# The final normalisation of all token tiles, moved under the last four experts of a mixture-of-experts kernel

## Chip, cores and metric

One core of a Trainium2 chip runs the kernel. The metric is the device time of one execution in microseconds, lower is better; for the kernel before it is the median of three runs.

## What is computed

One layer of an encoder over 2048 tokens of width 1024 (float32), with a mixer block ahead of the part that matters here:

```python
def rms_norm(x, g):
    xf = x.astype(jnp.float32)
    y = xf * lax.rsqrt(jnp.mean(xf * xf, axis=-1, keepdims=True) + NORM_EPS)
    return (y * g.astype(jnp.float32)).astype(x.dtype)
...
def expert_choice_moe(h, w_router, w1, w3, w2):
    B, L, D = h.shape
    cap = EC_CAPACITY * L // N_EXPERTS
    aff = jax.nn.softmax((h @ w_router).astype(jnp.float32), axis=-1)
    gates, idx = lax.top_k(jnp.swapaxes(aff, 1, 2), cap)
    xin = jax.vmap(lambda hb, ib: hb[ib])(h, idx)
    hid = jax.nn.silu(jnp.einsum('becd,edf->becf', xin, w1)) * jnp.einsum('becd,edf->becf', xin, w3)
    y = jnp.einsum('becf,efd->becd', hid, w2) * gates[..., None].astype(h.dtype)
    return jax.vmap(lambda yb, ib: jnp.zeros((L, D), yb.dtype).at[ib.reshape(-1)].add(yb.reshape(-1, D)))(y, idx)
...
        x = x + merged @ w_out[l]
        h = rms_norm(x, norm2_g[l])
        x = x + expert_choice_moe(h, w_router[l], w1[l], w3[l], w2[l])
    return rms_norm(x, final_g)
```

Each of the 16 experts picks its own 256 tokens. A token can be picked by several experts or by none, and the final RMSNorm needs the sum over all of them.

## The kernel before

The token rows x lie in DRAM as `acc` (acc_scratch), 16 tiles of 128 rows x 1024; the normalised rows h are beside them (h_scratch). Products run in three float32r passes over a high and a low part of each operand (`product`, lines 750 to 752).

**An expert** is 24 weight blocks of 128x1024 float32 (512 KB): 16 blocks of w1 and w3, alternating, then 8 of w2. SP loads them in order into a ring of four (`load_block`, L473): block n waits until `w_lo` of block n-4 is done. ScalarE copies a block to `w_hi` (`split_hi`, L1086), VectorE subtracts it for `w_lo` (`split_lo`, L1373), both three blocks ahead of TensorE (`AHEAD`). A block of w1 or w3 is 24 matmuls of 256 columns, a pair of blocks gives one of eight parts of the hidden layer; ScalarE's silu and VectorE's `hid` follow. A block of w2 is 12 matmuls of 512 columns. In between stand the next expert's things: `one_hot` on VectorE (L1631), the list of its tokens as 32 small matmuls (`make_list`, L922), read as row indices by `read_list`, a gather of its 256 rows by GpSimd (POOL) (L708), and four groups of transposes (`turn`, L933). The loop runs for all 16 experts alike, so in expert 15 this is done for a list that nobody uses.

**Output of an expert:** VectorE scales the w2 products with the gate into `y_t` (L1692, after each half), and POOL adds its two halves of 128 rows to `acc` with accumulating indirect DMAs (L723), the second after the first has landed; the order of the experts' sums in `acc` is kept by the semaphore `scattered`.

**The end:** all engines meet at `phase_end`, POOL by a drain (L728). Then `vector_last` and its partners normalise `acc` tile by tile: SP loads a tile into one of five `f_in` buffers (L507), ScalarE squares and sums it (L1253), VectorE makes the mean (L1705), ScalarE the root (L1256), VectorE the reciprocal (L1710) and the scaled tile in one of two `f_out` buffers (L1713), and POOL stores it (L699).

Of the kernel before, what the change touches and what calls it, by code (L numbers as in the profile page):

```python
# [21 lines left out]
I32 = mybir.dt.int32  # L22
# [13 lines left out]
LAST_IN, LAST_OUT = 5, 2  # L36
# [95 lines left out]
def layout(nc):  # L132
# [121 lines left out]
    b.ids = put("ids", [TILES, 2])  # L254
    b.g2_row = put("g2_row", [D])
# [53 lines left out]
    b.f_stat = put("f_stat", [2, 8])  # L309
# [3 lines left out]
def semaphores(nc):  # L313
# [151 lines left out]
def sync_program(nc, sp, b, s, d, t, out):  # L465
# [189 lines left out]
def pool_merge(pool, b, s, d, t, out):  # L655
# [39 lines left out]
    pool_experts(pool, b, s, d)  # L695

    for n in range(TILES):
        pool.wait_ge(s.f_ready, n + 1)
        pool.dma_start(out[n * P:(n + 1) * P, :], b.f_out[:, n % LAST_OUT]).then_inc(s.f_out[n % LAST_OUT], 16)  # L699
    for q in s.f_out:  # L700
        pool.wait_ge(q, 16 * TILES // LAST_OUT)

def pool_experts(pool, b, s, d):
# [9 lines left out]
    with pool.Fori(0, E) as i:  # L714
# [201 lines left out]
def tensor_experts(pe, b, s, main, blocks, take_block, product, next_main):  # L916
# [23 lines left out]
    with repeat(pe, E, [(main, 12), (blocks, MOE_BLOCKS)]) as i:  # L940
        pe.wait_ge(s.xin_ready, i * 4 + 4)
        for j in range(8):
# [273 lines left out]
def scalar_experts(act, b, s, split_hi, his, done):  # L1216
# [11 lines left out]
    with repeat(act, E, [(his, MOE_BLOCKS), (done, MOE_BLOCKS), (main, 12)]) as i:  # L1228
        start = main.value()
        for j in range(8):  # L1230
            split_hi()
            act.wait_ge(s.block_done, done.step())
            if j >= 1:
                act.wait_ge(s.main_free, start + j)
                act.activation(b.hid_hi[:, j - 1, :], b.hid[:, (j - 1) % 2, :], ACT.Copy).then_inc(s.hid_hi_done, 1)
            split_hi()
            act.wait_ge(s.block_done, done.step())
            act.activation(b.silu[:, j % 2, :], b.main[(main.n + j) % 4][:, 0:CAP], ACT.Silu).then_inc(s.silu_ready, 1)
        for j in range(8):
            split_hi()  # L1240
# [7 lines left out]
    act.drain().then_inc(s.phase_end, 1)
    for n in range(TILES):
        act.wait_ge(s.f_in[n % LAST_IN], 16 * (n // LAST_IN + 1))  # L1250
        if n >= 1:
            act.wait_ge(s.f_ssq, n)
        act.activation(b.f_square, b.f_in[:, n % LAST_IN], ACT.Square, accum_out=b.f_stat[:, n % 2, 0:1]).then_inc(s.f_ssq, 1)  # L1253
        if n >= 1:
            act.wait_ge(s.f_ms, n)
# [719 lines left out]
```

## Time and profile before

| | us |
|---|---|
| median of 3 runs | 3823.04 |
| lowest and highest | 3819.65, 3826.83 |
| span of the profiled execution | 3824.8 |
| mean granted clock of TensorE | 0.909 of full speed |
| TensorE, weight loads, VectorE, ScalarE, GpSimd busy | 86%, 70%, 49%, 37%, 7% |

The span goes from the first to the last instruction of one profiled execution, and the times of the rows are counted from its start; the profile lists no other time for that execution, and its span lies within the runs. Busy times are averages over stages that differ, so stretches are read one by one. A PE row is a matmul, PEld a weight load, DVE VectorE, ACT ScalarE, POOL GpSimd, SP SyncE.

### The profile page before, as it was taken

The page shows a single profiled execution, that of the slowest core. Times are in us where ns is not written, and L with a number is a line of the kernel's source. Part 1 is how long each engine was busy: PE and PEld are TensorE (multiplying, and loading weights), DVE is VectorE, ACT ScalarE, POOL GpSimd, SP SyncE. Part 2 cuts the span into 40 slices and gives each one's busy share as a digit, 9 for nine tenths or more (in the row PEclk, how much of TensorE's full clock was granted, in tenths as well). Part 3 has the DMA queues.
Part 4 walks back from the last instruction along what each step waited for, and adds up shares of the span by engine and source line. Part 5 has one row for each costly group of instructions (what it writes and reads, how often), then busy time and mean ns, then how long its engine had stood idle before and what let it go on. Part 6 is the DMA issues. An engine that isn't in the chain of part 4 may idle for free.

```text
span 3824.8 us, 50515 instructions
## 1 busy us (share of the span) xinstructions
PE 3271.0 (86%) x17194; PEld 2664.9 (70%) x17194; DVE 1869.1 (49%) x2689; ACT 1415.2 (37%) x2046; POOL 268.9 (7%) x388
## 2 busy tenths in 40 slices
PE   4568888989678699899999997728999999999991
PEld 1357777777322578788787786717999999999990
DVE  6236555565212243434434334365666666666663
ACT  3343333333134032322323323703544445444442
POOL 1100000000100000100100001000100000000001
PEclk9879999999679599999999999558999999999995
DMA  3652323232476442432523423504666666666666
GB/s 132 243 182 88 122 87 117 91 113 91 136 220 192 170 165 94 148 128 94 182 94 124 152 95 127 196 7 149 210 213 197 212 211 197 214 208 197 214 208 203
DMA packets 160577, 594.85 MB, mean 156 GB/s; under 512 B 18702, under 2 KB 19150, under 8 KB 155134
## 3 DMA queue, kind: packets, MB, share of 16 engines
q1 hardware_dynamic: 114640, 408.29, 32.0%
q0 software_dynamic: 45840, 185.29, 15.2%
q8 instruction: 58, 0.95, 0.1%
q14 instruction: 39, 0.32, 0.0%
HBM read 493.89 MB, written 101.72 MB: 156 GB/s over the span
## 4 chain that ended last, share of the span: by engine, by line
PE 72%; DMA 9%; DVE 7%; issue 6%; ACT 3%; POOL 1%; POOLq 1%; SPq 0%; DVEq 0%; ACTq 0%
PE psum L750 21%; PE psum L752 21%; PE psum L751 21%; DMA fft_c<-in_fft_tables_dram 2%; PE psum L1070 1%; DMA piece<-br_scratch 1%; DMA hT_scratch<-h_stage 1%; PE psum L1050 1%; PE psum L1058 1%; PE psum L1064 1%; DMA out_dram<-f_out 1%; PE psum L933 1%; ACT w_hi L1086 1%; DMA decay<-in_decay_dram 1%; PE psum L1027 1%
## 5 line engine op out<-in xcount | busy, mean ns | idle before, releaser
L1373 DVE TENSOR_TENSOR w_lo<-w_raw,w_hi 128x1024 fp32r<-128x1024 f32 x667 | 815.3, 1224 | 712.5 <-ACT w_hi L1086 704.9
L1086 ACT ACTIVATE w_hi<-w_raw 128x1024 fp32r<-128x1024 f32 x667 | 702.0, 1053 | 402.3 <-PE psum L752 375.7
L750 PE MATMUL psum<-h_lo,w_hi 128*128 128x512 f32 x1408 | 566.8, 403 | 66.9 <-DVE h_lo L1473 35.6
L750 PE MATMUL psum<-xin_lo,w_hi 128*128 128x256 f32 x2048 | 581.2, 284 | 1.6 <-DVE xin_lo L1649 1.6
L752 PE MATMUL psum<-xin_hi,w_lo 128*128 128x256 f32 x2048 | 580.8, 284 | 0.0
L751 PE MATMUL psum<-xin_hi,w_hi 128*128 128x256 f32 x2048 | 578.1, 282 | 0.0
L751 PE MATMUL psum<-h_hi,w_hi 128*128 128x512 f32 x1408 | 562.9, 400 | 0.0
L752 PE MATMUL psum<-h_hi,w_lo 128*128 128x512 f32 x1408 | 562.1, 399 | 0.0
L750 PEld LDWEIGHTS psum<-xin_lo,w_hi 128*128 128x128 f32 x2048 | 387.9, 189 | 2.7 <-issue 2.0
L751 PEld LDWEIGHTS psum<-xin_hi,w_hi 128*128 128x128 f32 x2048 | 387.8, 189 | 0.6
L752 PEld LDWEIGHTS psum<-xin_hi,w_lo 128*128 128x128 f32 x2048 | 386.7, 189 | 0.0
L750 PEld LDWEIGHTS psum<-h_lo,w_hi 128*128 128x128 f32 x1408 | 269.5, 191 | 132.4 <-DVE h_lo L1473 36.6
L752 PEld LDWEIGHTS psum<-h_hi,w_lo 128*128 128x128 f32 x1408 | 268.5, 191 | 65.6
L751 PEld LDWEIGHTS psum<-h_hi,w_hi 128*128 128x128 f32 x1408 | 269.0, 191 | 62.5
L1287 ACT ACTIVATE sig<-psum,cols 128x512 f32<-128x512 f32 x96 | 66.2, 689 | 382.9 <-PE psum L752 382.8
L750 PE MATMUL psum<-w_lo,hid_hi 128*128 128x512 f32 x512 | 207.3, 405 | 0.0
L752 PE MATMUL psum<-w_hi,hid_lo 128*128 128x512 f32 x512 | 202.3, 395 | 0.0
L751 PE MATMUL psum<-w_hi,hid_hi 128*128 128x512 f32 x512 | 201.9, 394 | 0.0
L752 PE MATMUL psum<-br_hi,w_lo 128*128 128x512 f32 x384 | 151.7, 395 | 0.0
L750 PE MATMUL psum<-br_lo,w_hi 128*128 128x512 f32 x384 | 151.7, 395 | 0.0
L751 PE MATMUL psum<-br_hi,w_hi 128*128 128x512 f32 x384 | 151.7, 395 | 0.0
L1813 DVE TENSOR_TENSOR fft_y<-psum,fft_h 128x512 f32<-128x512 f32 x64 | 44.2, 691 | 218.1 <-ACT fft_h L1342 203.2
(300 smaller groups left out, 4499.2 us busy)
## 6 DMA issues: line engine op xcount, KB each, us to landing
w_raw<-in_moe_blocks_dram SPq DMA_DIRECT2D x384, 512.0 KB, 3.5
w_raw<-in_p_blocks_dram SPq DMA_DIRECT2D x260, 512.0 KB, 3.3
piece<-br_scratch POOLq DMA_DIRECT2D x30, 512.0 KB, 5.9
hT_scratch<-h_stage POOLq DMA_DIRECT2D x5, 2048.0 KB, 13.6
h_raw<-hT_scratch POOLq DMA_DIRECT2D x20, 512.0 KB, 6.2
piece<-hT_scratch POOLq DMA_DIRECT2D x20, 512.0 KB, 9.0
x_in<-in_x_dram POOLq DMA_DIRECT2D x16, 512.0 KB, 5.2
decay<-in_decay_dram POOLq DMA_DIRECT2D x8, 1024.0 KB, 9.4
```

Of the source, the lines that this page charges most:

```text
L750: pe.matmul(o, a[0], c[1], start=first, stop=False)
L751: pe.matmul(o, a[0], c[0], start=False, stop=False)
L752: return pe.matmul(o, a[1], c[0], start=False, stop=last)
L933: mm = pe.transpose(b.turned[:, k * P:(k + 1) * P], b.gathered[:, h, (4 * half + k) * P:(4 * half + k + 1) * P], b.ident)
L1027: mm = pe.matmul(b.aux[j % 2][:, 0:E], b.h2_turned[:, j % 2, k, :], b.w_router[:, k, :], start=k == 0, stop=k == KT - 1)
L1050: pe.matmul(next_main(), b.dft_u[0:F1], b.u_in[0:F1, g % 2, t2 % 4 * HYW:(t2 % 4 + 1) * HYW], start=True, stop=True).then_inc(s.main_full, 1)
L1058: pe.matmul(next_aux(), b.fft_c[0:F1, h, j % 4, 0:P], b.fft_in[0:F1, h, j % 4, :], start=True, stop=True).then_inc(s.aux_full, 1)
L1064: pe.matmul(m[0:F1], b.fft_c[:, k // 4, k % 4, P:P + F1], b.fft_y[:, k % 2, :], start=True, stop=True).then_inc(s.main_full, 1)
L1086: act.activation(b.whi[slot], b.raw[slot], ACT.Copy).then_inc(s.hi_ready, 1)
L1287: act.activation(b.sig[:, aux.n % 4, :], b.main[main.n % 4], ACT.Sigmoid, bias=b.cols[:, col:col + 1]).then_inc(s.main_free, 1)
L1373: dve.tensor_tensor(b.wlo[slot], b.raw[slot], b.whi[slot].bitcast(F32), ALU.subtract).then_inc(s.w_ready, 1)
L1813: dve.tensor_tensor(b.fft_y[:, j % 2, :], b.aux[(aux.n - 1) % 2], b.fft_h[:, j % 2, :], ALU.mult).then_inc(s.aux_free, 1)
```

## The change

The last four experts (`LATE = 4`: 12 to 15) are written out instead of looped over, on TensorE, ScalarE, VectorE, SP and POOL. The final pass becomes 24 pieces of work instead of 16 tiles (`PASS_TILES`).

- Pieces 0 to 15 are the 16 tiles of `acc` as they are after expert 11. SP loads them between weight blocks (`load_at`), after the scatters of expert 11; ScalarE squares them (`square_at`), roots and reciprocals are taken in batches (`BATCHES`), VectorE scales them (`finish_at`) and POOL stores them. The numbers are weight blocks counted from the start of expert 12, 24 per expert. The scatters of expert 12 wait until all tiles have been loaded.
- Pieces 16 to 23 are the rows of experts 12, 13, 14 and 15, 128 each, fetched from `acc` by the experts' own indices (`idx_late`), normalised and written over the earlier result by index (`store_rows`). 16 to 19 are fetched after the scatters of expert 13, 20 to 23 after those of expert 14.
- Expert 15 does not scatter: its y is added to pieces 22 and 23 in SBUF, and these are normalised and stored after its last product.
- Expert 15 leaves out one_hot, list, gather and turns of a next expert, and SP loads no blocks after the last.
- `f_in` has eight buffers instead of five, `f_out` still two; `y_late` is a second y buffer.

```diff
...
 RT = 8
-LAST_IN, LAST_OUT = 5, 2
+LATE = 4
+PASS_TILES = TILES + 2 * LATE
+LAST_IN, LAST_OUT = 8, 2
+
+
+def load_at(n):
+    return 9 + 3 * n
+
+
+def square_at(n):
+    return 8 + 3 * n if n < TILES else 72 + n - TILES if n < 20 else 84 + n - 20
+
+
+BATCHES = [(0, 4, 18), (4, 8, 30), (8, 12, 42), (12, 16, 54), (16, 20, 76), (20, 22, 88)]
+
+
+def fetched(n):
+    return 16 * E + 32 * ((n - TILES) // 4 + 1)
+
+
+def finish_at(n):
+    return 19 + 3 * n if n < TILES else 77 + n - TILES if n < 20 else 89 + n - 20
 BITS = 30
 GRP, HEADS = 4, 4
 HYW = 512
...
+    b.f_ms = put("f_ms", [PASS_TILES])
+    b.f_root = put("f_root", [PASS_TILES])
+    b.f_scale = put("f_scale", [PASS_TILES])
+    b.gate_late = put("gate_late", [LATE, 2])
+    b.idx_late = put("idx_late", [LATE, 2], I32)
+    at[0] = late_at
     b.gf_row = put("gf_row", [D])
-    b.f_in = put("f_in", [LAST_IN, D])
...
     for buffer, name in ((b.iota, "iota"), (b.ones_f, "ones"), (b.lower_f, "lower"), (b.ids, "ids")):
         sp.dma_start(buffer, t["t_" + name]).then_inc(s.choice_in, 16)
-    with repeat(sp, E, [(loads, MOE_BLOCKS)]) as i:
+    with repeat(sp, E - LATE, [(loads, MOE_BLOCKS)]) as i:
         for j in range(RING, MOE_BLOCKS + RING):
             load_block(t["moe_blocks"][bass.ds(i * MOE_BLOCKS + j, 1)].rearrange("o p c -> p (o c)"))
-
-    sp.wait_ge(s.phase_end, 20)
     sp.dma_start(b.gf_row, t["gf_row"]).then_inc(s.gf_in, 16)
-    for n in range(TILES):
...
-        sp.dma_start(b.f_in[:, n % LAST_IN], d.acc[n * P:(n + 1) * P, :]).then_inc(s.f_in[n % LAST_IN], 16)
+    for at in range(RING, LATE * MOE_BLOCKS):
+        load_block(t["moe_blocks"][(E - LATE) * MOE_BLOCKS + at])
+        for n in range(TILES):
+            if load_at(n) == at:
+                if n == 0:
+                    sp.wait_ge(s.scattered, 32 * (E - LATE))
+                if n >= LAST_IN:
+                    sp.wait_ge(s.f_ready, n - LAST_IN + 1)
+                sp.dma_start(b.f_in[:, n % LAST_IN], d.acc[n * P:(n + 1) * P, :]).then_inc(s.rows_in[n % LAST_IN], 16)
     for n, q in enumerate(s.raw):
-        sp.wait_ge(q, 16 * (8 + NCH * (P1_BLOCKS + P3_BLOCKS) + E * MOE_BLOCKS + RING) // RING)
+        sp.wait_ge(q, 16 * (8 + NCH * (P1_BLOCKS + P3_BLOCKS) + E * MOE_BLOCKS) // RING)
...
-    pool.wait_ge(s.scattered, 32 * E)
+
+    def gather_next(e):
+        pool_wait(pool, s, s.idx_ready, e + 2)
+        pool_wait(pool, s, s.turned_full, e * 4 + 4)
+        gather()
+
+    def scatter(e, h):
+        pool_wait(pool, s, s.scattered, e * 32 + 16 * h)
+        pool_wait(pool, s, s.main_free, e * 12 + (free + 11 + h))
+        pool.indirect_dma_start(out=d.acc, out_offset=bass.IndirectOffsetOnAxis(ap=b.idx_late[:, e - (E - LATE), h:h + 1], axis=0),
+                                in_=[b.y_late, b.y_t][e % 2][:, h], in_offset=None, compute_op=ALU.add).then_inc(s.scattered, 16)
+
+    def store(n):
+        pool_wait(pool, s, s.f_ready, n + 1)
+        pool.dma_start(out[n * P:(n + 1) * P, :], b.f_out[:, n % LAST_OUT]).then_inc(s.f_out[n % LAST_OUT], 16)
+
+    def fetch_rows(n):
+        at = (n - TILES) // 2, n % 2
+        pool_wait(pool, s, s.f_ready, n - LAST_IN + 1)
+        pool_wait(pool, s, s.now_ready, E - LATE + at[0] + 1)
+        pool.indirect_dma_start(out=b.f_in[:, n % LAST_IN], out_offset=None, in_=d.acc,
+                                in_offset=bass.IndirectOffsetOnAxis(ap=b.idx_late[:, at[0], at[1]:at[1] + 1], axis=0)).then_inc(s.gathered[n % 2], 16)
+
+    def store_rows(n):
+        at = (n - TILES) // 2, n % 2
+        pool_wait(pool, s, s.f_ready, n + 1)
+        for q in range(2):
+            pool_wait(pool, s, s.f_out[q], 16 * (n // 2))
+        pool.indirect_dma_start(out=out, out_offset=bass.IndirectOffsetOnAxis(ap=b.idx_late[:, at[0], at[1]:at[1] + 1], axis=0),
+                                in_=b.f_out[:, n % LAST_OUT], in_offset=None).then_inc(s.f_out[n % LAST_OUT], 16)
+
+    e = E - LATE
+    gather_next(e)
+    for n in range(0, 6):
+        store(n)
+    gather_next(e + 1)
+    for n in range(6, 12):
+        store(n)
+    for q in s.rows_in:
+        pool_wait(pool, s, q, 32 + 32)
+    scatter(e, 0)
+    store(12)
+    scatter(e, 1)
+    gather_next(e + 2)
+    store(13)
+    scatter(e + 1, 0)
+    store(14)
+    scatter(e + 1, 1)
+    store(15)
+    pool_wait(pool, s, s.scattered, 32 * (e + 2))
+    for n in range(16, 20):
+        fetch_rows(n)
     for q in s.gathered:
-        pool.wait_ge(q, 16 * (E + 1))
-    pool.drain().then_inc(s.phase_end, 1)
+        pool_wait(pool, s, q, fetched(17))
+    scatter(e + 2, 0)
+    scatter(e + 2, 1)
+    pool_wait(pool, s, s.scattered, 32 * (e + 3))
+    for n in range(20, 24):
+        fetch_rows(n)
+    for n in range(16, 24):
+        store_rows(n)
+    for q in s.gathered:
+        pool.wait_ge(q, fetched(PASS_TILES - 1))
+    for q in s.f_out:
+        pool.wait_ge(q, 16 * PASS_TILES // LAST_OUT)
 
 
...
+    def expert(e, more):
+        pe.wait_ge(s.xin_ready, e * 4 + 4)
...
-            if j == 4:
-                make_list(i + 1)
+            if j == 4 and more:
+                make_list(e + 1)
...
+                if not half and more:
+                    turn(j, e + 1)
+
+    with repeat(pe, E - LATE, [(main, 12), (blocks, MOE_BLOCKS)]) as i:
+        expert(i, True)
+    for e in range(E - LATE, E):
+        expert(e, e < E - 1)
...
+    def root(a, e, k):
+        act.wait_ge(s.f_ms, k + 1)
+        act.activation(b.f_root[:, a:e], b.f_ms[:, a:e], ACT.Sqrt).then_inc(s.f_sqrt, 1)
+
+    def square(n):
+        if n < TILES:
+            act.wait_ge(s.rows_in[n % LAST_IN], 32 + 16 * (n // LAST_IN + 1))
+        else:
+            act.wait_ge(s.gathered[n % 2], fetched(n))
+        if n >= 1:
+            act.wait_ge(s.f_ssq, n)
+        act.activation(b.f_square, b.f_in[:, n % LAST_IN], ACT.Square, accum_out=b.f_ssq[:, n:n + 1]).then_inc(s.f_ssq, 1)
+
+    def last_pass(at):
+        for n in range(PASS_TILES - 2):
+            if square_at(n) == at:
+                square(n)
+        for k, (first, end, when) in enumerate(BATCHES):
+            if when == at:
+                root(first, end, k)
+
+    def expert(i, late):
...
+            if late != LATE - 1 or j < 8 - AHEAD:
+                split_hi()
             act.wait_ge(s.block_done, done.step())
...
+
+    with repeat(act, E - LATE, [(his, MOE_BLOCKS), (done, MOE_BLOCKS), (main, 12)]) as i:
+        expert(i, None)
+    for late in range(LATE):
+        expert(E - LATE + late, late)
+    for n in range(PASS_TILES - 2, PASS_TILES):
+        act.wait_ge(s.main_free, main.value(n - PASS_TILES + 1))
+        square(n)
+    root(PASS_TILES - 2, PASS_TILES, len(BATCHES))
...
-    with repeat(dve, E, [(los, MOE_BLOCKS), (blocks, MOE_BLOCKS), (main, 12), (link, 5)]) as i:
+    def mean_square(a, e):
+        dve.wait_ge(s.f_ssq, e)
+        dve.tensor_scalar(b.f_ms[:, a:e], b.f_ssq[:, a:e], 1.0 / D, 1e-6, ALU.mult, ALU.add).then_inc(s.f_ms, 1)
+
+    def scale(a, e, k):
+        dve.wait_ge(s.f_sqrt, k + 1)
+        done(dve.reciprocal(b.f_scale[:, a:e], b.f_root[:, a:e]))
+
+    def finish(n):
+        if n >= LAST_OUT:
+            dve.wait_ge(s.f_out[n % LAST_OUT], 16 * (n // LAST_OUT))
+        dve.scalar_tensor_tensor(out=b.f_out[:, n % LAST_OUT], in0=b.f_in[:, n % LAST_IN], scalar=b.f_scale[:, n:n + 1], in1=b.gf_row,
+                                 op0=ALU.mult, op1=ALU.mult).then_inc(s.f_ready, 1)
+
+    def last_pass(at):
+        for k, (first, end, when) in enumerate(BATCHES):
+            if when == at:
+                mean_square(first, end)
+            if when + 1 == at:
+                scale(first, end, k)
+        for n in range(PASS_TILES - 2):
+            if finish_at(n) == at:
+                finish(n)
+
...
-            if j == 0:
+            if j == 0 and more:
                 one_hot(i + 1)
...
+                if late is None:
+                    dve.wait_ge(s.scattered, i * 32)
+                done(dve.tensor_copy(b.gate_now if late is None else b.gate_late[:, late], b.gate_next))
...
+            if j == 5 and more:
                 read_list(i + 1)
+            if late is not None:
+                last_pass(at + 2 * j)
...
+            if late is not None:
+                last_pass(at + 2 * j + 1)
...
+            gate = b.gate_now if late is None else b.gate_late[:, late]
+            if late and half == 0 and more:
+                dve.wait_ge(s.scattered, 32 * (E - LATE + late - 1))
             for h in range(2):
-                dve.tensor_scalar(b.y_t[:, h, half * CH:(half + 1) * CH], b.main[main.n % 4], b.gate_now[:, h:h + 1], None, ALU.mult
-                                  ).then_inc(s.main_free, 1)
+                cols = slice(half * CH, (half + 1) * CH)
+                if more:
+                    y = b.y_late if late in (0, 2) else b.y_t
+                    dve.tensor_scalar(y[:, h, cols], b.main[main.n % 4], gate[:, h:h + 1], None, ALU.mult).then_inc(s.main_free, 1)
+                else:
+                    slot = (PASS_TILES - 2 + h) % LAST_IN
+                    dve.wait_ge(s.gathered[h], fetched(PASS_TILES - 2 + h))
+                    dve.scalar_tensor_tensor(out=b.f_in[:, slot, cols], in0=b.main[main.n % 4], scalar=gate[:, h:h + 1], in1=b.f_in[:, slot, cols],
+                                             op0=ALU.mult, op1=ALU.add).then_inc(s.main_free, 1)
                 main.step()
...
+    for late in range(LATE):
+        expert(E - LATE + late, late)
+    mean_square(PASS_TILES - 2, PASS_TILES)
+    scale(PASS_TILES - 2, PASS_TILES, len(BATCHES))
+    finish(PASS_TILES - 2)
+    finish(PASS_TILES - 1)
...
```

## Rows read from the trace of the kernel before

**Rows 1.** The page: its first line.

```profile
span 3824.8 us, 50515 instructions
```

**Rows 2.** Stretches: length, busy us (instructions) per engine, clock, DMA share, GB/s.

```profile
2606.90:2677.80 70.90, 70.90 (x525) 66.34 (x525) 44.61 (x55) 32.50 (x45) 1.96 (x2) 0.99 0.56 186
3599.50:3670.40 70.90, 70.90 (x530) 66.33 (x529) 46.16 (x57) 34.64 (x47) 5.41 (x4) 1.00 0.65 207
3740.40:3824.80 84.40, 0.01 (x1) 0.00 (x0) 24.38 (x50) 22.47 (x49) 11.81 (x18) 0.53 0.69 218
3775.00:3810.00 35.00, 0.00 (x0) 0.00 (x0) 13.85 (x28) 13.31 (x29) 4.91 (x10) 0.50 0.97 305
```

**Rows 3.** The chain that ended last, from 3700 us: start, us, what.

```profile
3719.07 0.44 PE psum L933 x4
...
3742.04 6.12 DMA acc_scratch<-y_t,idx_now
...
3749.14 6.30 DMA acc_scratch<-y_t,idx_now
3755.47 6.75 POOLq L728
...
3773.09 5.00 DMA out_dram<-f_out
...
3820.09 0.53 POOL out_dram L699
```

**Rows 4.** Groups, 3740 us to the end: busy us, mean ns, idle before.

```profile
L1713 DVE SCALAR_TENSOR_TENSOR f_out<-f_in,f_stat,gf_row 128x1024 f32<-128x1024 f32 x16 | 20.5, 1284 | 25.8 <-DMA out_dram<-f_out 25.6
L1253 ACT ACTIVATE f_square<-f_in 128x1024 f32<-128x1024 f32 x16 | 16.9, 1055 | 35.8 <-DMA f_in<-acc_scratch 35.7
...
L1256 ACT ACTIVATE f_stat<-f_stat 128x1 f32<-128x1 f32 x15 | 3.0, 199 | 17.2 <-DVE f_stat L1705 17.2
L1253 ACT ACTIVATION_READ_ACCUMULATOR f_square<-f_in 128x1 f32 x16 | 3.0, 186 | 0.0
L1710 DVE RECIPROCAL f_stat<-f_stat 128x1 f32<-128x1 f32 x16 | 2.5, 154 | 1.4 <-ACT f_stat L1256 1.4
...
L1692 DVE TENSOR_SCALAR y_t<-psum,gate_now 128x512 f32<-128x512 f32 x2 | 1.4, 748 | 0.4 <-PE psum L752 0.4
L1256 ACT ACT_TABLE_LOAD x1 | 1.3, 1283 | 0.0
```

**Rows 5.** TensorE's timeline around the list matmuls of an expert.

```profile
3556.30 0.96 PE L922 MATMUL psum<-values,onehot 128*128 x32
3557.12 0.36 PE L750 MATMUL psum<-xin_lo,w_hi 128*128 128x256 f32 x1
```

**Rows 6.** Timelines of VectorE and ScalarE at the start of expert 15.

```profile
3673.51 4.42 DVE L1631 TENSOR_TENSOR onehot<-iota,place 128x4096 bf16<-128x4096 f32 x1
...
3680.84 1.23 DVE L1373 TENSOR_TENSOR w_lo<-w_raw,w_hi 128x1024 fp32r<-128x1024 f32 x1
...
3688.70 1.06 ACT L1086 ACTIVATE w_hi<-w_raw 128x1024 fp32r<-128x1024 f32 x1 [1.50 <-DMA w_raw<-in_moe_blocks_dram]
```

**Rows 7.** DMA queues in one expert: packets, MB, share of 16 engines.

```profile
q1 hardware_dynamic: 3460, 12.60, 51.1%
q0 software_dynamic: 576, 2.10, 13.9%
```

**Rows 8.** Scatters, weight loads, gathers: POOL's time, and times to landing.

```profile
L723 POOL DMA_INDIRECT acc_scratch<-y_t,idx_now x30: 1597/1711/2334, 2678.8 to 3678.3; - x30
...
DMA to landing us min/median/max: 6.1/8.0/10.6
...
DMA to landing us min/median/max: 3.1/3.4/8.6
...
3704.89 1.01 POOL L708 DMA_INDIRECT gathered<-h_scratch,idx_next  x1 [24.38 <-issue]
...
gathered<-h_scratch,idx_next POOLq DMA_INDIRECT x34, 5.3
```

More of the change, by code:

```diff
@@ L254, in layout @@
     b.ids = put("ids", [TILES, 2])
+    late_at = at[0]
     b.g2_row = put("g2_row", [D])
@@ L694, in pool_merge, with pool_experts @@
     pool.sem_inc(s.h2_stored, 1)
[L695 to L704, printed above, removed]
+    pool_experts(pool, b, s, d, out)
+def pool_experts(pool, b, s, d, out):
     def gather():
@@ L713, in pool_experts @@
     free = FREE3 + 32 * NCH
-    with pool.Fori(0, E) as i:
+    with pool.Fori(0, E - LATE) as i:
         pool_wait(pool, s, s.idx_ready, i + 2)
@@ L1227, in scalar_experts @@
         input_hi(q, 0)
-    with repeat(act, E, [(his, MOE_BLOCKS), (done, MOE_BLOCKS), (main, 12)]) as i:
+    def root(a, e, k):
[17 more added lines that the diff above has]
+    def expert(i, late):
         start = main.value()
+        blocks = -1 if late is None else MOE_BLOCKS * late
         for j in range(8):
@@ L1244, in scalar_experts @@
                 act.activation(b.hid_hi[:, 7, :], b.hid[:, 1, :], ACT.Copy).then_inc(s.hid_hi_done, 1)
-            if j < 4:
+            if j < 4 and late != LATE - 1:
                 input_hi(j, i + 1)
+            if late is not None:
+                last_pass(blocks + 16 + j)
         main.step(12)
[L1248 to L1255, printed above, removed]
-            act.activation(b.f_stat[:, (n - 1) % 2, 2:3], b.f_stat[:, (n - 1) % 2, 1:2], ACT.Sqrt).then_inc(s.f_sqrt, 1)
-    act.wait_ge(s.f_ms, TILES)
-    act.activation(b.f_stat[:, 1, 2:3], b.f_stat[:, 1, 1:2], ACT.Sqrt).then_inc(s.f_sqrt, 1)
+    with repeat(act, E - LATE, [(his, MOE_BLOCKS), (done, MOE_BLOCKS), (main, 12)]) as i:
[6 more added lines that the diff above has]
+    root(PASS_TILES - 2, PASS_TILES, len(BATCHES))
 def scalar_merge(act, b, s, split_hi, his, done):
@@ L1673, in vector_experts @@
                 hidden_lo(j - 1, i)
-            if j == 5:
+            if j == 5 and more:
                 read_list(i + 1)
+            if late is not None:
+                last_pass(at + 2 * j)
             split_lo()
@@ L1682, in vector_experts @@
             main.step()
+            if late is not None:
+                last_pass(at + 2 * j + 1)
         for half in range(2):
             for j in range(4):
-                split_lo()
+                if more or 4 * half + j < 8 - AHEAD:
+                    split_lo()
                 dve.wait_ge(s.block_done, blocks.step())
@@ L1689, in vector_experts @@
                         hidden_lo(7, i)
[L1690 to L1693 removed]
+                    if more:
+                        input_lo(j, i + 1)
+                if late is not None:
+                    last_pass(at + 16 + 4 * half + j)
+            gate = b.gate_now if late is None else b.gate_late[:, late]
@@ L1694, in vector_experts @@
                 main.step()
-    dve.drain().then_inc(s.phase_end, 1)
-def vector_last(dve, b, s, done):
+    with repeat(dve, E - LATE, [(los, MOE_BLOCKS), (blocks, MOE_BLOCKS), (main, 12), (link, 5)]) as i:
+        expert(i, None)
     dve.wait_ge(s.gf_in, 16)
-    for n in range(TILES + 1):
-        if n < TILES:
-            r = b.f_stat[:, n % 2]
-            dve.wait_ge(s.f_ssq, n + 1)
-            dve.tensor_scalar(r[:, 1:2], r[:, 0:1], 1.0 / D, 1e-6, ALU.mult, ALU.add).then_inc(s.f_ms, 1)
-        if n >= 1:
-            m = n - 1
-            r = b.f_stat[:, m % 2]
-            dve.wait_ge(s.f_sqrt, m + 1)
-            done(dve.reciprocal(r[:, 3:4], r[:, 2:3]))
-            if m >= LAST_OUT:
-                dve.wait_ge(s.f_out[m % LAST_OUT], 16 * (m // LAST_OUT))
-            dve.scalar_tensor_tensor(out=b.f_out[:, m % LAST_OUT], in0=b.f_in[:, m % LAST_IN], scalar=r[:, 3:4], in1=b.gf_row, op0=ALU.mult, op1=ALU.mult
-                                     ).then_inc(s.f_ready, 1)
+    for late in range(LATE):
+        expert(E - LATE + late, late)
```

37 lines of the change are left out of this document (15 added, 22 removed).

## Prediction, on record before the changed kernel ran

> **What bounds the kernel now.** I first read the span and its division by stretches [rows 1, 2]. Between 2606.9 us and 3740.4 us the sixteen experts run, each 70.9 us long, and TensorE is busy for all 70.90 us of it at a granted clock of 1.00, the 2.4 GHz level (the first pass 0.99). Sixteen times that fills the stage, so inside it no transfer and no other engine sets the time. VectorE works 46.2 us of the 70.9, ScalarE 34.6, and the DMA engines are 65% busy at 207 GB/s. After 3740.4 us TensorE does nothing: 84.4 us, 2.2% of the span, in which the two last scatters and the final normalisation run alone.
>
> Second, the chain that ended last, at its end [rows 3]: two scatters one behind the other (6.12 and 6.30 us), 6.75 us at the POOL drain, then sixteen turns of load, square, scale and store. The turns do not run at the speed of any engine: from the first of 16 stores at 3773.09 us to the last at 3820.09 us it is 3.1 us per tile, two per 6.3 us, because f_out has two buffers and a store takes 5 us to land. VectorE's scaling of a tile takes 1.28 us and ScalarE's square 1.06 + 0.19 us [rows 4], so both have room for it elsewhere.
>
> **The change part by part.** The sum starts from the profiled span, 3824.8 us. That is 1.8 us above the median of the three runs, 3823.04, and inside their range; the page gives no separate time for what lies around this span, so I carry 1.8 us over as a constant.
>
> *Removed: the tail*, 84.4 us [rows 2]. Base: 3740.4 us.
>
> *Removed in expert 15: the work for an expert that does not exist.* No list and no turns: the 32 list matmuls take 0.82 us (3556.30 to 3557.12) [rows 5], a group of four transposes 0.44 us [rows 3], four of them 1.76. TensorE is full, so all 2.6 us come off. Four weight loads of 512 KB, a one-hot of 4.42 us on VectorE [rows 6] and a gather go too; they were hidden and give only room.
>
> *Added: a new tail.* Counted from the last matmul's end:
> - The first add of y into a fetched row tile, 128x512 out of PSUM, replaces a y_t of 0.75 us [rows 4]: +0.8. The second is hidden behind the first square.
> - Two squares at 1.25 us with their accumulator reads: +3.35.
> - Root 0.20, reciprocal 0.15 [rows 4], a mean square as small as the reciprocal, and three hand-offs of about 0.05: +4.0. The root needs no table load, since the root of batch (20, 22) came before and nothing but squares and copies stood between.
> - Two scalings at 1.28: +5.3 and +6.6.
> - Two stores by index. Before shows no such store without accumulation. POOL spends 1.0 us on a gather and 1.7 on a scatter [rows 8], so the second is issued between +6.9 and +7.4. Landing is bounded below by the last plain store, 3820.09 to the end of the span, 4.7 us, and above by an accumulating scatter under load, 8.0 us [rows 3, 8]. A row gather, 5.3 us [rows 8], moves the same 128 rows of 4 KB without accumulation; I take that: about +12.4, bounds +11.6 and +15.4.
>
> *Moved under experts 12 to 15, priced at nothing while covered.* VectorE gets 22 scalings, 28 us over four experts; from 46.2 us an expert rises to at most 55 of 70.9. ScalarE gets 22 squares (27.5 us) and six switches to the root's table and back, 34.6 to about 46 us. Both are far from 70.9. The scaling on top of a one-hot [rows 6] delays a w_lo by 1.3 us, and weights stand three blocks (8.6 us of TensorE) ahead. Without this cover each would cost its own length.
>
> *The SP queue.* f_in of tile 0 stands behind load_block(9) of expert 12 and waits until both scatters of expert 11 have landed; load_block(10) and all later ones are queued behind it. The wait comes in place of that for w_lo of block 6, which in expert 15 of before ends 12.6 us after its start at 3669.5 us [rows 6]. The second scatter is issued 8.7 us after the last expert's end [rows 3] and lands 6.1 to 10.6 us later [rows 8], so SP goes on at 15 to 19.3 us. With f_in and two weight loads in flight, 7 us of landing (loads of the block bunch after the one-hot landed in 3.1 to 8.6 us [rows 8]) and 2.3 us for hi and lo, block 10 is ready at 25 to 29; TensorE wants it at 10 x 2.9 = 29 (70.9 us over 24 blocks is 2.95, a w1 or w3 block a little less). That is 0, at worst 1 us. The profile shows the same place tight already: ScalarE waited 1.5 us for a weight block there [rows 6].
>
> *DMA throughput.* In the dense stretch, some 28 blocks (83 us) with loads and stores of the pass together, one tile pair (1.05 MB) goes per three blocks (8.86 us), 118 GB/s; weights are 12.6 MB per expert, 178 GB/s; gathers 15 [rows 7]. That is 311 GB/s. The scatters of experts 12 and 13 wait until after it. The sustained rate that the old tail shows is 305 GB/s at a DMA share of 0.97 [rows 2]. If that were the ceiling, 2% of 83 us, 1.6 us, would come out late; if it was only as much as two buffers let out, 0. The Trainium skill ("DMA: Bandwidth & Descriptors", Where 436 GB/s comes from) puts the limit per core of HBM to SBUF traffic at about 358 GB/s, both cores of a pair active; by that figure 311 fits and this term is 0. The 35 us at 305 GB/s are the densest stretch that I read in before, so the trace does not decide it.
>
> *POOL's queue in expert 15.* store_rows(16) stands behind four fetches, which wait for both scatters of expert 14: landed about 15 to 19 us in, four fetches at 1.3 us, first row store at 21 to 25, landed at 27 to 31. VectorE meets finish(18) at about 23.6 us and stops for f_out: 3.4 to 7 us. Queued behind it are finish(19) and w_lo of blocks 11 and 12, which TensorE wants at 31.7 and 34.6. In the good case w_lo 11 ends at 29.5 and w_lo 12 at 32.3, in the bad one both are about 1.5 us late. So 0 to 2 us.
>
> All stalls together: 0 to 5 us; I take 1, as in most rows the cover holds.
>
> **Sum:** 3824.8 - 84.4 - 2.6 + 12.4 + 1.0 = 3751.2 us of span, less 1.8 is 3749.4 us, 73.6 us (1.9%) faster. Its own bounds: 3824.8 - 84.4 - 2.6 + 11.6 - 1.8 = 3747.6, and with 15.4 and 5 us 3756.4; with the runs' own scatter 3744 to 3758.
>
> **Rivals.**
> *Late queues.* The chain scatter, fetch, store of rows in expert 15 slips by a block or more, because every step is an indirect DMA under load. In its favour: accumulating scatters took up to 10.6 us among weight loads [rows 8], and VectorE stops in program order. Against: the margin is counted above in microseconds and fails by few. Each extra landing of 3 us behind finish(18) passes through to TensorE; two or three slips, or a slow last store, give 6 to 20 us: 3756 to 3770.
>
> *Weights starved through the pass, or by the code.* If loads of the pass and weights together came through at 265 GB/s, the stretch of 83 us would need 83 x 311/265 = 97.5, 14 us more; with the stores behind it up to 30: 3763 to 3785. Against: 305 GB/s was reached. Loads from SP and stores from POOL share that rate in the tail. By the Trainium skill ("DMA: Bandwidth & Descriptors", Issuing engines are not separate DMA queues) transfers of all issuing engines interleave on the same 16 DMA engines, so POOL's stores do take from SP's weights; the tail's rate is that of both together and does not speak against it. The four experts written out also make TensorE read new code instead of its loop; the first pass through the loop body, new code as well, took no longer than the others (70.90 us busy in 70.90) [rows 2].
>
> *Slower than before.* TensorE runs at full clock because it never pauses; in the old tail its granted clock is 0.50, the 1.2 GHz level [rows 2]. If weights came late block after block, the clock could fall, and an expert's 68 us of matmuls would take twice as long. The 73.6 us gained are gone after 1.1 of the four experts at the low level: 3823 us and up. It needs gaps all through the pass; nothing above gives more than single ones.
>
> *The tail isn't shortened.* The row stores depend on expert 15's list, fetched 40 us before its end, so I see no way for this beyond the first rival.
>
> **How the numbers follow.** Forecast 0.73 (3744 to 3758); late queues 0.16; starved 0.07; slower 0.03; the remaining 0.01 for a time under 3744. The range reaches from 3744 into the first rival, to 3762, which leaves out less than 0.2. A change within 0.2% (7.6 us) is about what a measurement can't tell from none; all cases but the slower one and the far end of the starved lie beyond it: faster 0.96, same 0.01, slower 0.03.
>
> **What would show it.** Right: the last matmul ends near 3738 us on a span of 3751, with TensorE busy in every stretch of experts 12 to 15 at clock 1.00; after it about 12.4 us, of which the last row store is over 5; no table load there; expert 15 about 68.3 us long; VectorE idle 3 to 7 us in expert 15 behind a landing of out_dram. Wrong: w_lo or w_hi waiting for w_raw with TensorE idle behind them around block 10 of expert 12 or block 11 of expert 15; a granted clock under 1.00; a row store that lands in over 8 us.

## The result: 1.55% faster, 14 us short of the forecast

The changed kernel took 3763.16 us (median of 4 runs, 3760.14 to 3767.36) against 3822.7 us for the kernel before on the same chip; the ratio is 0.9845, 95% interval 0.9831 to 0.9859. The gain is 59.5 us where 73.6 were forecast, and the time lies 1.2 us above the upper end of the range.

The page of the changed kernel: span, TensorE busy and granted clock in 40 slices, DMA share.

```profile
span 3765.8 us, 49635 instructions
...
PE   4568888888678879999999999654999999999997
...
PEclk9879999999769689999999999656999999999998
DMA  3652323232376452442432523511666666667885
```

Stretches of the changed kernel (columns as in [rows 2]): experts 12, 13 and 14, then expert 15, then the tail.

```profile
3457.00:3528.00 71.00, 71.00 (x531) 66.42 (x530) 48.51 (x61) 39.12 (x59) 7.23 (x6) 1.00 0.79 262
3528.00:3599.00 71.00, 71.00 (x531) 66.43 (x530) 55.34 (x69) 45.99 (x67) 7.00 (x10) 1.00 0.85 315
3599.00:3670.00 71.00, 71.00 (x531) 66.44 (x531) 53.03 (x66) 39.08 (x53) 17.89 (x16) 1.00 0.90 294
3668.50:3748.60 80.10, 70.13 (x481) 65.37 (x479) 41.48 (x53) 37.28 (x54) 13.64 (x12) 0.94 0.65 221
3748.60:3765.80 17.20, 0.00 (x0) 0.00 (x0) 4.23 (x6) 2.50 (x5) 1.96 (x2) 0.58 0.15 61
```

TensorE is full through experts 12 to 14 (71.00 of 71.00 us at clock 1.00), while the DMA rate rises from 207 GB/s [rows 2] to 262, 315 and 294. The pass itself is therefore hidden. Expert 15 lasts 80.1 us with TensorE busy for 70.1 of them at clock 0.94, and the tail 17.2 us where it was 84.4. Those two stretches hold all of the miss. TensorE's timeline and VectorE's in expert 15:

```profile
3699.97 0.28 PE L835 MATMUL psum<-xin_hi,w_lo 128*128 128x256 f32 x1
3710.20 0.58 PE L833 MATMUL psum<-xin_lo,w_hi 128*128 128x256 f32 x1 [9.94 <-DVE w_lo L1487]
3710.57 0.42 PE L834 MATMUL psum<-xin_hi,w_hi 128*128 128x256 f32 x1
3710.79 0.42 PE L835 MATMUL psum<-xin_hi,w_lo 128*128 128x256 f32 x1
```

```profile
3693.64 0.42 DVE L1822 TENSOR_TENSOR hid<-psum,silu 128x256 f32<-128x256 f32 x1
3707.72 1.28 DVE L1783 SCALAR_TENSOR_TENSOR f_out<-f_in,f_scale,gf_row 128x1024 f32<-128x1024 f32 x1 [13.66 <-DMA out_dram<-f_out,idx_late]
3708.92 1.22 DVE L1487 TENSOR_TENSOR w_lo<-w_raw,w_hi 128x1024 fp32r<-128x1024 f32 x1
```

A single gap of 9.94 us stands before block 11 of expert 15, and TensorE waited for VectorE's w_lo. VectorE itself had been idle for 13.66 us for a landing of `out_dram`: it stood at finish(18). After the gap the matmuls of 256 columns start 0.22 us apart instead of 0.12; from 3710.2 to 3713.6 us the granted clock is 0.50, the 1.2 GHz level, then it is back near 1.00. Without a gap expert 15 takes 68.6 us (the first experiment below), so the low clock cost 80.1 - 9.9 - 68.6 = 1.6 us more.

What VectorE waited for is to be read in POOL's timeline, and beside it the times to landing of late scatters (L756) and fetches (L767) of that kernel:

```profile
3616.41 1.64 POOL L756 DMA_INDIRECT acc_scratch<-y_late,idx_late  x1 [1.11 <-DVE hid L1822]
...
3650.19 2.63 POOL L756 DMA_INDIRECT acc_scratch<-y_t,idx_late  x1 [7.96 <-DMA acc_scratch<-y_t,idx_late]
...
3661.49 1.00 POOL L767 DMA_INDIRECT f_in<-acc_scratch,idx_late  x1 [8.06 <-issue]
...
3665.30 0.99 POOL L767 DMA_INDIRECT f_in<-acc_scratch,idx_late  x1 [0.31 <-issue]
3677.16 1.61 POOL L756 DMA_INDIRECT acc_scratch<-y_late,idx_late  x1 [10.87 <-issue]
3686.18 2.42 POOL L756 DMA_INDIRECT acc_scratch<-y_late,idx_late  x1 [7.41 <-DMA acc_scratch<-y_late,idx_late]
3696.32 1.00 POOL L767 DMA_INDIRECT f_in<-acc_scratch,idx_late  x1 [7.71 <-issue]
...
3701.39 0.98 POOL L775 DMA_INDIRECT out_dram<-f_out,idx_late  x1 [0.31 <-issue]
```

```profile
L756 POOL DMA_INDIRECT acc_scratch<-y_late,idx_late x4: 1613/2032/2599, 3616.4 to 3686.2; - x4
...
DMA to landing us min/median/max: 6.5/9.5/12.4
...
L767 POOL DMA_INDIRECT f_in<-acc_scratch,idx_late x8: 937/963/1005, 3661.5 to 3700.1; - x8
...
DMA to landing us min/median/max: 4.1/6.8/10.8
```

Expert 15 starts at 3668.5 us. Its predecessor's y is ready then, yet the first scatter goes out at 3677.16, 8.7 us in, because it waits for the fetches of pieces 16 to 19, the last of which was issued at 3665.30 and took 10.8 us to land. The second goes out at 3686.18, the fetches of 20 to 23 from 3696.32 on, and the row store of piece 16 at 3701.39, 32.9 us in; it lands at 3707.7.

The tail, by the timelines of POOL, VectorE and ScalarE, and the DMA traffic of 3748 to 3766 us in 40 slices of 0.45 us:

```profile
3748.80 1.41 DVE L1849 SCALAR_TENSOR_TENSOR f_in<-psum,gate_late,f_in 128x512 f32<-128x512 f32 x2 [8.26 <-PE psum L835]
3749.82 1.06 ACT L1326 ACTIVATE f_square<-f_in 128x1024 f32<-128x1024 f32 x1 [11.23 <-DVE f_in L1849]
...
3751.08 1.06 ACT L1326 ACTIVATE f_square<-f_in 128x1024 f32<-128x1024 f32 x1
...
3752.91 2.48 DVE L1783 SCALAR_TENSOR_TENSOR f_out<-f_in,f_scale,gf_row 128x1024 f32<-128x1024 f32 x2
3755.20 1.01 POOL L775 DMA_INDIRECT out_dram<-f_out,idx_late  x1 [16.28 <-DVE f_out L1783]
3756.51 0.95 POOL L775 DMA_INDIRECT out_dram<-f_out,idx_late  x1 [0.30 <-issue]
```

```profile
DMA  0000000000000000000599799600000000000000
GB/s 0 0 0 0 0 0 0 0 0 0 0 0 0 0 0 0 0 0 0 228 419 382 273 373 410 246 0 0 0 0 0 0 0 0 0 0 0 0 0 0
```

Up to the issue of the last store it is 7.9 us (forecast 6.9 to 7.4). The last bytes move in the 26th slice, up to about 3759.6 us. From there to the end of the span at 3765.8 us no row shows work, about 6 us.

### The profile page after: what moved, and what is told of

The parts are those of the page before. It is cut to its first block, busy times and chain, and to the rows that moved or that the text cites. A ratio compares the mean times of both kernels' runs of the same rounds, so it can differ in the third digit from the quotient of the medians.

```text
span 3765.8 us, 49635 instructions
## 1 busy us (share of the span) xinstructions
PE 3265.9 (87%) x17145; PEld 2660.5 (71%) x17146; DVE 1862.4 (49%) x2666; ACT 1416.5 (38%) x2048; POOL 283.1 (8%) x400
## 4 chain that ended last, share of the span: by engine, by line
PE 71%; DMA 10%; DVE 7%; issue 7%; ACT 4%; POOL 1%; POOLq 0%; SPq 0%; DVEq 0%; ACTq 0%
PE psum L833 21%; PE psum L835 21%; PE psum L834 21%; DMA fft_c<-in_fft_tables_dram 2%; PE psum L1157 1%; DMA hT_scratch<-h_stage 1%; DMA piece<-br_scratch 1%; PE psum L1137 1%; PE psum L1145 1%; PE psum L1151 1%; PE psum L1016 1%; ACT w_hi L1173 1%; DMA decay<-in_decay_dram 1%; DMA acc_scratch<-y_late,idx_late 1%; DMA acc_scratch<-y_t,idx_late 1%
## 5 line engine op out<-in xcount | busy, mean ns | idle before, releaser
L833 PE MATMUL psum<-xin_lo,w_hi 128*128 128x256 f32 x2048 | 582.2, 284 | 11.5 <-DVE w_lo L1487 9.9
## 6 DMA issues: line engine op xcount, KB each, us to landing
hT_scratch<-h_stage POOLq DMA_DIRECT2D x5, 2048.0 KB, 13.7
```

Of the source, the lines that this page charges most:

```text
L833: pe.matmul(o, a[0], c[1], start=first, stop=False)
```

## Experiments

The part ahead of the experts, which no edit touches, ends at another time in each profile: the first expert matmul starts between 2594.7 and 2610.4 us. So each profile is read in two pieces: **stage**, from that matmul to the end of the last one, and **tail**, from there to the end of the span. Each ratio is against the kernel before on the same chip. The intervals of the edited kernels overlap, so their medians do not rank them; stage and tail do, and each of these is read from one execution. Kernels with the same end of program have tails of 16.9 to 17.6 us, and the three with the same schedule in expert 15 and full stores have gaps of 7.3 to 9.9 us: a smaller difference between two such kernels says little.

| kernel | stage | gaps of TensorE | tail | median, ratio to before |
|---|---|---|---|---|
| before | 1136.3 | 0 | 84.4 | 3822.7 |
| changed | 1145.1 | 9.9 | 17.2 | 3763.16, 0.9845 (0.9831 to 0.9859) |
| later scalings | 1133.6 | 0 | 17.2 | 3753.0, 0.9818 (0.9796 to 0.9841) |
| four f_out | 1133.6 | 0 | 17.6 | 3752.61, 0.9818 (0.9802 to 0.9835) |
| stores first | 1137.8 | 2.7 | 16.9 | 3751.74, 0.9813 (0.9796 to 0.9829) |
| drain ahead | 1143.6 | 7.3 | 12.1 | 3756.39, 0.9834 (0.9814 to 0.9853) |
| last two direct | 1143.5 | 8.0 | 16.6 | one run, 3768.6 |
| thin stores | 1141.3 | 5.7 | 17.2 | one run, 3757.17 |
| later, drain | 1137.2 | 2.0 | 12.2 | 3748.0, 0.9791 (0.9775 to 0.9807) |
| later, drain, half squares | 1134.0 | 0.3 | 11.2 | 3751.03, 0.9806 (0.9790 to 0.9822) |
| four f_out, early drain | 1133.5 | 0 | 15.6 | one run, 3745.32 |
| four f_out, drain, half squares | 1133.8 | 0 | 11.3 | 3746.93, 0.9802 (0.9788 to 0.9816) |

**Later scalings.**

```diff
-    return 19 + 3 * n if n < TILES else 77 + n - TILES if n < 20 else 89 + n - 20
+    return 19 + 3 * n if n < TILES else 82 + n - TILES if n < 20 else 89 + n - 20
```

> Edit: the scalings of pieces 16 to 19 stand five weight blocks later in VectorE's program (82 to 85 instead of 77 to 80), nothing else. Theory A (VectorE stops in program order for an f_out buffer, behind it wait w_lo of blocks 11 and following): the 9.9 us gap of TensorE and the 1.8 us of low clock behind it are gone, span about 3754, time about 3751.5. Theory B (weights or indirect DMAs of expert 15 come too slowly in themselves): the gap stays or moves, time 3760 to 3763.

Measured: the gap is gone, expert 15 runs at clock 1.00, and the stage is 11.5 us shorter: 9.9 of the gap and 1.6 of the low clock behind it. VectorE still waited 3.4 us for a buffer, unseen by TensorE. Expert 15 and the tail of this kernel:

```profile
3668.70:3737.30 68.60, 68.60 (x482) 64.00 (x480) 41.56 (x53) 37.40 (x54) 14.02 (x12) 1.00 0.74 251
3737.30:3754.50 17.20, 0.02 (x1) 0.00 (x0) 4.22 (x6) 2.50 (x5) 1.97 (x2) 0.62 0.15 61
```

**Four f_out buffers.**

```diff
-LAST_IN, LAST_OUT = 8, 2
+LAST_IN, LAST_OUT = 8, 4
...
-        for q in range(2):
-            pool_wait(pool, s, s.f_out[q], 16 * (n // 2))
+        for q in range(LAST_OUT):
+            pool_wait(pool, s, s.f_out[q], 16 * ((n // 2 * 2 - q + LAST_OUT - 1) // LAST_OUT))
```

> Edit: four f_out buffers instead of two, all places as they are. Theory A: scaling 18 and 19 find a free buffer, so the gap is gone as in the run with the later scalings, time about 3751.5. Theory B: unchanged, about 3763. If the stores instead of the buffers held the end, the tail would shrink too; I expect it unchanged at about 17 us.

Measured: no gap, the same stage, the tail as before the edit. Here all of POOL's queue is as late as in the changed kernel (store of piece 16 issued 33 us into expert 15), and it costs nothing, since nobody in front of the weights waits for it. Both edits together settle theory A against B: the weights came in time, and the late row store cost TensorE time only because VectorE waited for its buffer ahead of the next w_lo.

**Stores of 16 and 17 first.**

```diff
+    store_rows(16)
+    store_rows(17)
     pool_wait(pool, s, s.scattered, 32 * (e + 3))
     for n in range(20, 24):
         fetch_rows(n)
-    for n in range(16, 24):
+    for n in range(18, 24):
         store_rows(n)
```

> Edit: POOL stores pieces 16 and 17 before it waits for the second scatter of expert 14 and before the four fetches, instead of after them. Theory A with the queue order as the cause of the late buffer: the store of 16 is issued at about 3690 instead of 3701 and lands near 3697, VectorE waits 3 us instead of 13.7, TensorE's gap is 0 to 1 us, time 3751 to 3753. If the slow landing among other transfers and not the order made it late, half of the gap or more stays: 3757 or more.

Measured: VectorE waits 4.6 us instead of 13.7, TensorE 2.7 instead of 9.9. VectorE's timeline:

```profile
3697.45 1.28 DVE L1785 SCALAR_TENSOR_TENSOR f_out<-f_in,f_scale,gf_row 128x1024 f32<-128x1024 f32 x1 [4.63 <-DMA out_dram<-f_out,idx_late]
3698.65 1.22 DVE L1489 TENSOR_TENSOR w_lo<-w_raw,w_hi 128x1024 fp32r<-128x1024 f32 x1
```

The order in POOL's queue made most of TensorE's gap; the rest is that the store, issued at 3689.4 us, lands 8 us later, with the second scatter still in flight. I expected a gap of 0 to 1 us.

**A drain ahead of the last two stores.**

```diff
-    for n in range(16, 24):
+    for n in range(16, 22):
+        store_rows(n)
+    pool.drain()
+    for n in range(22, 24):
         store_rows(n)
```

> Edit: a POOL drain ahead of the last two row stores, in a stretch of 16 us in which POOL waits anyway. After the last store has landed (about 3760 us) the span of the changed kernel goes on for 5.9 us, before the change 1.8. 
Measured: the tail falls from 17.2 to 12.1 us. The drain in the middle, in its own view, and the tail of this kernel:

```profile
L808 POOLq DRAIN  x1: 7987/7987/7987, 3729.9 to 3729.9; - x1
...
3740.80:3752.90 12.10, 0.00 (x0) 0.00 (x0) 4.23 (x6) 2.50 (x5) 1.96 (x2) 0.67 0.22 87
```

The drain takes 8.0 us while POOL would only wait, and the end of the program is 5.1 us shorter. So part of the end can be paid earlier, as theory C has it. The bytes of the last store stop about 1 us before the end of the span here and about 6 in the changed kernel; in the kernel before, where the drain of L728 (6.75 us) stood ahead of the final pass [rows 3], it is about 2. No row shows a drain at the end of the program: that the end contains one is inferred from these three. Of the 6.8 us between the two medians 1.5 lie in the stage, where the gap happened to be 7.3 us, so the drain is priced by the tail alone.

**Last two stores direct.** The last two pieces go to rows 0 to 255 by plain DMAs, so this kernel leaves out the final rows of expert 15's tokens.

```diff
+        pool.dma_start(out[(n - 22) * P:(n - 21) * P, :], b.f_out[:, n % LAST_OUT]).then_inc(s.f_out[n % LAST_OUT], 16)
```

> Edit: the last two pieces are stored by plain DMAs to rows 0 to 255 instead of by index (so the rows of expert 15 are not updated in the output); nothing else. Counted from the last matmul's end the changed kernel's tail is 17.2 us. 
Measured: tail 16.6 us, 0.6 less, which is within the spread of such tails; the bytes again stop about 6 us before the end. Theory D asked for 11 us and falls.

**Thin stores.** This kernel leaves out 7/8 of the columns of the plain tile stores.

```diff
-        pool.dma_start(out[n * P:(n + 1) * P, :], b.f_out[:, n % LAST_OUT]).then_inc(s.f_out[n % LAST_OUT], 16)
+        pool.dma_start(out[n * P:(n + 1) * P, 0:128], b.f_out[:, n % LAST_OUT, 0:128]).then_inc(s.f_out[n % LAST_OUT], 16)
```

> Edit: the 16 plain tile stores carry only columns 0 to 127 of 1024 (7/8 of that part of the output is left out); every wait and instruction stays. Theory E (the scatters and fetches of experts 12 to 14 were slow because the pass's stores and the weights shared the DMA engines): the median landing of the six late scatters falls from 9.5 us to 8 or less, expert 14's first scatter, 8.7 us after the start of expert 15 in the changed kernel, is issued at 5 or less, and TensorE's gap of 9.9 us shrinks to 5 or less. Theory F (the scatters take that long beside the weight loads alone, and only the number of steps in POOL's queue counts): landings 9 us or more, gap 8 us or more.

Measured: in between. POOL's timeline:

```profile
3654.41 1.42 POOL L767 DMA_INDIRECT f_in<-acc_scratch,idx_late  x1 [0.30 <-issue]
3663.96 2.36 POOL L756 DMA_INDIRECT acc_scratch<-y_late,idx_late  x1 [8.14 <-DVE y_late L1845]
3673.85 2.19 POOL L756 DMA_INDIRECT acc_scratch<-y_late,idx_late  x1 [7.53 <-DMA acc_scratch<-y_late,idx_late]
3683.51 1.69 POOL L767 DMA_INDIRECT f_in<-acc_scratch,idx_late  x1 [7.48 <-DVE f_out L1783]
...
3689.89 0.98 POOL L775 DMA_INDIRECT out_dram<-f_out,idx_late  x1 [0.31 <-issue]
```

Expert 15 starts at 3662.1 us here, so its predecessor's first scatter goes out 1.9 us in instead of 8.7: the traffic of the stores had made POOL's chain late by the start of expert 15. The median landing of the scatters is 8.7 us instead of 9.5 (I had asked for 8 or less), and a gap of 5.7 us stays, since in expert 15 the two scatters take 8 to 9 us each in both kernels. Three kernels with this schedule and full stores had gaps of 9.9, 7.3 and 8.0 us, so by this one run the stores' traffic makes 2 to 4 us of the gap; the rest is put down to the serial chain of scatter, scatter, four fetches, store.

**Both remedies together.** The edits of the later scalings and of the drain.

> Edit: both the later scalings of pieces 16 to 19 and the drain ahead of the last two stores. If the two effects are independent: expert stage 1133.6 us as with the later scalings alone, tail 12.1 us as with the drain alone, together 16.6 us less than the changed kernel, time about 3746.5. If the drain collides with the later stores of pieces 20 and 21, the tail stays over 13 us.

Measured: the tail is 12.2 us as expected, but a gap of 2.0 us is back, in the w2 blocks: with two buffers finish(18), at block 84 now, waited 7.0 us for the store of 16, where it had been 3.4 us in the first experiment. The later place only just suffices.

**Half squares.** On top of it, ScalarE squares columns 0 to 511 of pieces 22 and 23 under the second half of expert 15 into `f_half`; the tail squares the rest, and VectorE adds both:

```diff
+    dve.scalar_tensor_tensor(out=b.f_ms[:, PASS_TILES - 2:PASS_TILES], in0=b.f_ssq[:, PASS_TILES - 2:PASS_TILES], scalar=D * 1e-6,
+                             in1=b.f_half, op0=ALU.add, op1=ALU.add).then_inc(s.f_ms, 1)
```

> Edit: the former, and the squares of pieces 22 and 23 are split: their first 512 columns, complete after the first half of expert 15, are squared under the second half; the tail squares only the other 512. Two squares of 1.28 us become two of about 0.75: tail 1.0 us shorter than with the drain, about 11.1 us, stage unchanged at 1133.6; time about 3745.5, hardly to be told from the former by the runs, to be seen in the trace.

Measured: tail 11.2, stage 1134.0 with a gap of 0.3. The runs do not tell it from the former, as expected.

**Four buffers with an early drain.** The drain stands behind the gather of expert 12.

> Edit: four f_out buffers and a POOL drain 200 us before the end, after the gather of expert 12 (some 70 indirect DMAs of the loop lie before it, 14 and the 24 plain and indirect stores behind it). With four buffers alone the tail was 17.6 us. If the dear drain pays for all DMAs issued since the last one in proportion to their number, the early drain is the long one and the tail falls by half of the 5 us or more, to 15 or less. If any handful of DMAs since the last drain makes it dear, the tail stays at 17 to 17.6 us.

Measured: tail 15.6 us, 2.0 less than with four buffers alone, between the two answers. About 4.6 us of the end are left behind the last bytes, against 6.5 with four buffers alone; it is one run. The drain itself took longer than the one 250 us later, though fewer DMAs had been issued before it (since the drain before: 52 indirect and 16 plain ones by the program, not some 70 indirect ones; behind it come 26 indirect and 16 plain):

```profile
L780 POOLq DRAIN  x1: 12401/12401/12401, 3482.6 to 3482.6; - x1
```

What sets the length of a POOL drain stays open: 12.4 us right behind two gathers, 8.0 to 8.4 us right behind two row stores in four kernels, 6.7 us in the kernel before, where all scatters had landed, and at four places after plain DMAs alone 1.4, 2.6, 4.4 and 7.1 us. So neither indirect DMAs nor their number explain it. Shown is that a drain near the end takes 5 us off the tail and one 250 us earlier 2 us; by what rule is not.

**Four buffers, drain, half squares.**

> Edit: four f_out buffers instead of two, the scalings of pieces 16 to 19 where the change has them, the drain ahead of the last two stores, and the split squares of pieces 22 and 23. The later scalings left gaps of 2.0 and 0.3 us in two kernels, four buffers none, so the expert stage should be 1133.6 us without a gap and the tail 11.2 us: 17.5 us less than the changed kernel, 3745.7 us, ratio to the kernel before 0.980 or less.

Measured nearly as expected: stage 1133.8, no gap, tail 11.3, together 17.2 us less than the changed kernel; 3746.93 us, ratio 0.9802 (0.9788 to 0.9816), against 0.9845 (0.9831 to 0.9859) for the change as it was. The runs do not tell it from the two kernels with later scalings and drain. Its tail:

```profile
3744.47 1.41 DVE L1865 SCALAR_TENSOR_TENSOR f_in<-psum,gate_late,f_in 128x512 f32<-128x512 f32 x2 [8.26 <-PE psum L840]
3745.30 0.63 ACT L1386 ACTIVATE f_square<-f_in 128x512 f32<-128x512 f32 x1 [2.22 <-DVE f_in L1865]
...
3746.14 0.63 ACT L1386 ACTIVATE f_square<-f_in 128x512 f32<-128x512 f32 x1
...
3746.89 0.16 DVE L1876 SCALAR_TENSOR_TENSOR f_ms<-f_ssq,f_half 128x2 f32<-128x2 f32 x1 [1.01 <-ACT f_square L1386]
...
3747.52 2.48 DVE L1799 SCALAR_TENSOR_TENSOR f_out<-f_in,f_scale,gf_row 128x1024 f32<-128x1024 f32 x2
3750.01 0.95 POOL L777 DMA_INDIRECT out_dram<-f_out,idx_late  x1 [15.24 <-DVE f_out L1799]
3751.26 0.95 POOL L777 DMA_INDIRECT out_dram<-f_out,idx_late  x1 [0.30 <-issue]
```

## Why the prediction was wrong

The direction and the bulk hold; the interval missed because one stall was priced at 0 to 2 us and came to 11.5 with its low clock, and the wait at the end of the program, about 6 us, was not priced at all. Either alone would have left the time inside the range: 3749.4 + 10.5 = 3759.9, and 3749.4 + 4.8 = 3754.2. In spans: forecast 3751.2, measured 3765.8.

- *The tail is removed; list and turns of expert 15 come off (2.6 us).* Right: 84.4 us are gone, and the stage without a gap is 1133.6 us against 1136.3, 2.7 less.
- *Work under the experts costs nothing.* Right: TensorE full in experts 12 to 14, VectorE at most 55.3 and ScalarE 46.0 us of 71.
- *SP queue, 0 to 1 us.* Right: SP waited 8.6 us for the scatter before it loaded tile 0, and TensorE had no gap in expert 12. SP's waits in the changed kernel, from 3450 us on:

```profile
SPq L535 <- DMA acc_scratch<-y_t,idx_now: 8.6, 1, 8.6
```

- *DMA throughput, 0 or 1.6 us.* It was 0. The 305 GB/s of the old tail was what two buffers let out: the pass ran at 315 GB/s over 71 us without a gap. The rivals of starved weights and of slow new code fall with that. The Trainium skill ("DMA: Bandwidth & Descriptors", Where 436 GB/s comes from) has about 358 GB/s as one core's share with both cores of a pair active; this kernel runs on one core, so no run here shows that case. The 315 GB/s lie below it, single slices of the tail above it (419). In one reading on new code I was wrong: the loop's first pass starts at 2604.1, not at 2606.9 us, and its first 4.6 us run at 1.2 GHz, 0.22 us from matmul to matmul, so it was some 2 us longer than the others.
- *POOL's queue in expert 15, 0 to 2 us.* **This step failed.** I named the place, the waiting instruction and the block right: VectorE reached finish(18) 25.6 us in (forecast 23.6), and TensorE stood before block 11. But "landed about 15 to 19 us in" took for granted that POOL is free when expert 14's y is ready. I had not followed its queue back: the scatters of experts 12 and 13, held until all tiles are loaded, come four in a row from 3616.4 us on at 9.4 to 13.3 us each, then four fetches, and these 60 us end at 3676 us, 6 us after the y. The scatters landed 26.7 us in, the first row store 39.2 (forecast 27 to 31). Storing 16 and 17 first takes 7.2 of the 9.9 us away, thin stores 2 to 4: order and traffic overlap, and the order weighs more. The rival "late queues", with a chance of 0.16, had this mechanism, and its 3756 to 3770 us hold the measured time. That is in part luck: 4.8 us of the miss are the end of the tail, which it did not contain.
- *The clock.* I put the loss of clock only into the rival "slower than before"; a single gap of 9.9 us already cost 1.6 us behind it, and in the six kernels with gaps of 2 us or more the stage is longer by 1.5 to 2.7 us than the gap alone makes it.
- *New tail, 12.4 us (11.6 to 15.4).* Mis-sized: 17.2. The computing and the issues took 7.9 us as against 6.9 to 7.4, the landing 3.4 instead of 5.3, and the end of the program about 6 us that I had at nothing, though the row for it was on view in the 6.75 us of L728 [rows 3]: I took that drain to be removed, and by the experiments a wait of this kind had moved to the end of the program. My lower bound of 4.7 us, from the last plain store to the end of the span, held about 2 us of such an end without my seeing it. With a drain elsewhere the tail is 12.1; that this is near the forecast 12.4 is luck, as computing took more and the landing less.

Sum: 3751.2 + 10.5 (stall and clock 11.5 instead of 1.0) + 4.8 (tail) - 0.7 (the experts started 0.6 us earlier in this profile, and the stage without a gap is 0.1 shorter than forecast) = 3765.8, as measured.

## What to carry to other kernels

When work is moved under a full engine, cost is not in the busy times but in who stands in front of whom: follow each serial queue back over the whole stretch, with landing times under the new load, not only from the point where its result is wanted. An optional wait (a free output buffer) must not stand in program order ahead of work that feeds the bound engine; two more buffers or a later place gave back 11.5 us. A drain that vanishes from the middle may come back at the end of the program: put it where the engine waits anyway.

## What the runs showed of the hardware

A POOL drain took 6.7 us where all indirect DMAs before it had landed, 8.0 to 12.4 us right behind two new ones, and 1.4 to 7.1 us after plain DMAs. The span went on for about 6 us after the last bytes, and for about 1 us where a drain had ended 11 us before the last store was issued. In the changed kernel accumulating scatters of 128 rows of 4 KB landed after 6.5 to 12.4 us in stretches with 286 to 300 GB/s in all, after 8.0 and 9.0 us at 234; in the kernel before it was 6.1 to 10.6 us in experts with 207 on average [rows 2, 8]. A row store by index without accumulation landed after 3.3 to 7.7 us in the changed kernel and after up to 12.4 in the edited ones; its issue took some 0.95 us of POOL's time.
